# Ten convolved tiles of an input projection in wide products, with the scaling of two latents moved behind them

**Profile.** One profiled execution on the slowest core, in us unless ns is written; L12 is line 12 of the kernel. 1 busy time (PEld: TensorE's weight loads), 2 busy tenths in 40 slices (PEclk: granted clock), 3 DMA queues, 4 the chain that ended last, 5 costly groups with the idle time before them and its releaser, 6 DMA issues.

```text
span 1170.2 us, 17906 instructions
## 1 busy us (share of the span) xinstructions
PE 1156.5 (99%) x6507; PEld 1009.3 (86%) x6507; DVE 893.9 (76%) x1246; ACT 663.5 (57%) x880; POOL 41.6 (4%) x41
## 2 busy tenths in 40 slices
PE   8999999999999999999999999999999999999997
PEld 8789998998888888888888888888888888888885
DVE  6976897887966778776786777777787777777777
ACT  6746665677655576455545645554554555454455
POOL 0000038000000000000000000000000000000000
PEclk9999999999999999999999999999999999999999
DMA  9876767444856456675857676575757566575751
GB/s 353 257 184 169 212 161 194 123 144 167 266 186 193 160 144 180 192 203 159 223 182 193 184 206 180 174 195 169 217 182 210 179 197 191 160 205 179 216 181 72
DMA packets 303060, 220.66 MB, mean 189 GB/s; under 512 B 11036, under 2 KB 263720, under 8 KB 302120
## 3 DMA queue, kind: packets, MB, share of 16 engines
q1 hardware_dynamic: 302728, 219.41, 63.9%
q10 hardware_dynamic: 288, 0.66, 0.1%
HBM read 217.94 MB, written 2.11 MB: 188 GB/s over the span
## 4 chain that ended last, share of the span: by engine, by line
PE 95%; DVE 2%; DMA 2%; ACT 1%; issue 0%; SPq 0%; DVEq 0%; ACTq 0%
PE bank L1541 33%; PE bank L1547 18%; PE bank L1513 10%; PE bank L1514 10%; PE bank L1515 10%; PE bank L1516 2%; PE bank L1517 2%; PE bank L1518 2%; DMA raw<-in_cross_wkv_dram 2%; PE bank L1628 1%; PE bank L1659 1%; PE bank L1570 1%; PE bank L1579 1%; PE bank L1581 1%; PE bank L1592 1%; PE bank L1638 1%
## 5 line engine op out<-in xcount | busy, mean ns | idle before, releaser
L901 DVE TENSOR_TENSOR lo<-raw,hi 128x2048 fp32r<-128x2048 f32 x195 | 446.5, 2290 | 112.2 <-ACT hi L450 102.9
L450 ACT CAST hi<-raw 128x2048 fp32r<-128x2048 f32 x194 | 369.9, 1913 | 96.0 <-PE bank L1515 89.2
L1541 PE MATMUL bank<-ux,hi 128*128 128x512 f32 x1760 | 422.9, 392 | 1.3 <-DVE ux L953 1.2
L1541 PEld LDWEIGHTS bank<-ux,hi 128*128 128x128 f32 x1760 | 323.8, 188 | 66.2 <-DVE ux L953 3.1
L1547 PEld LDWEIGHTS bank<-ux,lo 128*128 128x128 f32 x1760 | 225.6, 191 | 9.3 <-issue 0.9
L1547 PE MATMUL bank<-ux,lo 128*128 128x256 f32 x1760 | 230.1, 283 | 0.0
L1513 PE MATMUL bank<-hi,ch 128*128 128x512 f32 x462 | 180.7, 391 | 0.0
L1514 PE MATMUL bank<-lo,ch 128*128 128x512 f32 x462 | 179.5, 389 | 0.0
L1515 PE MATMUL bank<-hi,cl 128*128 128x512 f32 x462 | 179.5, 388 | 0.0
L855 ACT COPY arena<-bank 128x256 f32<-128x256 f32 x88 | 32.8, 372 | 195.3 <-PE bank L1547 195.2
L1419 DVE SCALAR_TENSOR_TENSOR arena<-arena,vecs 128x255 f32<-128x255 f32 (+1 forms) x176 | 85.2, 484 | 24.4 <-DVE arena L1419 3.6
(11 more groups left out here) (265 smaller groups left out, 1020.3 us busy)
## 6 DMA issues: line engine op xcount, KB each, us to landing
raw<-in_ffn_w_up_dram SPq DMA_DIRECT2D x88, 1024.0 KB, 5.9
raw<-in_ffn_w_down_dram SPq DMA_DIRECT2D x44, 1024.0 KB, 5.1
raw<-in_w_in_dram SPq DMA_DIRECT2D x28, 1024.0 KB, 5.7
raw<-in_w_out_dram SPq DMA_DIRECT2D x16, 1024.0 KB, 5.1
raw<-in_cross_wkv_dram SPq DMA_DIRECT2D x7, 1024.0 KB, 11.9
raw<-in_cross_wq_dram SPq DMA_DIRECT2D x4, 1024.0 KB, 5.4
raw<-in_cross_wo_dram SPq DMA_DIRECT2D x4, 1024.0 KB, 5.0
arena<-x_rows_dram SPq DMA_DIRECT2D x2, 1024.0 KB, 14.3
```

What stands on the lines that cost most here:

```text
L450: a.mark(act.copy(hi[:, n % RING, :], raw[:, n % RING, :]), S("hi_ready"))
L901: d.mark(dve.tensor_tensor(lo[:, n % RING, :], raw[:, n % RING, :], hi[:, n % RING, :].bitcast(F32), ALU.subtract), S("lo_ready"))
L1541: pe.matmul(bank[b][:, :], hi[:, s, k * P:(k + 1) * P], ux[:, k, :, :].rearrange("p a b -> p (a b)"), start=(k == 0), stop=False)
```

**Old kernel.**

- time, median of 3 runs: 1173.38 us (1171.46 to 1173.42)
- the profiled execution's own time: 1171.99 us
- its span: 1170.2 us
- TensorE (PE) busy: 1156.5 us (99%)
- VectorE (DVE) busy: 893.9 us (76%)
- ScalarE (ACT) busy: 663.5 us (57%)
- the chain that ended last, by engine: PE 95%, DVE 2%, DMA 2%, ACT 1%
- granted clock of TensorE: 0.998

**Computes.**

```python
u = rmsnorm(h, norm_mix)
proj = u @ w_in                          # 2048 x 3660 columns
p_mla, p_ssm, p_swa = jnp.split(proj, [MLA_COLS, MLA_COLS + SSM_COLS], axis=-1)
# MLA: two latents, each normed before its up-projection
c_q, c_kv, k_r = jnp.split(p_mla, [512, 768], axis=-1)
q  = rmsnorm(c_q, q_norm) @ w_uq
kv = rmsnorm(c_kv, kv_norm) @ w_ukv
# SSD: 1280 columns are convolved over time, then split in x, B and C
z, xbc, dt_raw = jnp.split(p_ssm, [768, 768 + 1280], axis=-1)
xbc = silu(causal_dwconv(xbc, conv_w, conv_b))      # 4 taps
w = (C @ B^T) * lmat * dt                # the SSD weights, per head
y_diag = w @ x
```

**Patch.** The ten convolved tiles are made by `wide_product`. For each, ScalarE copies the upper half of the bank into `convraw` (`conv_low`), VectorE adds the lower half to it (`conv_sum`), and the convolution's first tap is then taken from `convraw` (before, from the bank). The taps and SiLU of a tile come one tile later in the engines' lists. A bank is free once `conv_sum` has run, where before it was free after ScalarE's two reads. VectorE's `feature_scale` of both latents (a reciprocal, four refining steps and a product each) and the clearing of the `swa_key` pads move behind the last convolved tile; `feature_hi` (ScalarE) and `feature_lo` (VectorE) of the latents move accordingly.

```diff
+            def conv_low(n):
+
+                wait_product(n)
+                a.mark(act.copy(convraw[:, n % RING, :], bank[n % 3][:, T:2 * T]), S("low_taken"))
+
             def conv_first(n):
 
                 c = n - N_XBC
-                wait_product(n)
-                if c >= RING:
-                    act.wait_ge(S("xbc_ready").sem, c - RING + 1)
-                a.mark(act.activation(convacc[:, n % RING, :], bank[n % 3][:, 0:T], ACT.Identity,
+                act.wait_ge(S("tile_summed").sem, summed(n))
+                a.mark(act.activation(convacc[:, n % RING, :], convraw[:, n % RING, :], ACT.Identity,
                                       scale=vecs[:, V_CW + 30 + c:V_CW + 31 + c], bias=vecs[:, V_CB + c:V_CB + c + 1]), S("conv_first"))
-                a.mark(act.copy(convraw[:, n % RING, :], bank[n % 3][:, 0:T]), S("tile_taken"))
...
-                if n == 24:
-                    feature_hi("cq", cq_raw, 4, ch, V_CQ)
                 if n in (22, 23, 24):
                     take_x_tok(n - 22)
-                conv_first(n)
                 if n > N_XBC:
+                    conv_first(n - 1)
+                conv_low(n)
+                if n > N_XBC + 1:
+                    conv_silu(n - 2)
+                if n == N_QKV - 1:
+                    conv_first(n)
                     conv_silu(n - 1)
             for n in range(N_QKV, N_QKV + 6):
                 split(n + 2)
                 if n == N_QKV:
                     conv_silu(n - 1)
                 if n == N_QKV + 1:
+                    feature_hi("cq", cq_raw, 4, ch, V_CQ)
+                if n == N_QKV + 3:
                     feature_hi("ckv", cq_raw[:, 4:6, :], 2, ch[:, 4:6, :], V_CKV)
...
+            def conv_sum(n):
+
+                dve.wait_ge(S("low_taken").sem, summed(n))
+                d.mark(dve.tensor_tensor(convraw[:, n % RING, :], bank[n % 3][:, 0:T], convraw[:, n % RING, :], ALU.add), S("tile_summed"))
+
             def conv_rest(n):
 
                 c = n - N_XBC
-                dve.wait_ge(S("tile_taken").sem, TAKEN_XBC + c + 1)
+                dve.wait_ge(S("conv_first").sem, c + 1)
...
-                if n == 23:
-                    feature_scale("cq", cq_raw[:, 0:4, :], 4, rtmp_a)
-                conv_rest(n)
-                if n == 24:
-                    feature_scale("ckv", cq_raw[:, 4:6, :], 2, rtmp_b)
-                    for g in range(2):
-                        for half in range(2):
-                            ins = dve.memset(swa_key[g][half][64 - 64 * half:128 - 64 * half, :], 0.0)
-                            d.mark(ins, S("pads_ready") if g and half else step)
-
+                conv_sum(n)
+                if n > N_XBC:
+                    conv_rest(n - 1)
+                if n == N_QKV - 1:
+                    conv_rest(n)
             split(N_QKV + 2)
-            feature_lo("cq", cq_raw, 4, ch, cl, V_CQ)
+            feature_scale("cq", cq_raw[:, 0:4, :], 4, rtmp_a)
             for g in range(2):
                 dve.wait_ge(S("cb_done").sem, g + 1)
                 go(dve.tensor_tensor(cbm[:, g, :], bank[6 + g][:, 0:384], tab[:, C_CAUSAL:C_CAUSAL + 384], ALU.mult), S("cb_masked"))
             sum_halves(N_QKV)
             split(N_QKV + 3)
+            feature_scale("ckv", cq_raw[:, 4:6, :], 2, rtmp_b)
+            for g in range(2):
+                for half in range(2):
+                    ins = dve.memset(swa_key[g][half][64 - 64 * half:128 - 64 * half, :], 0.0)
+                    d.mark(ins, S("pads_ready") if g and half else step)
...
                 split(n + 2)
+                if n == N_SSD:
+                    feature_lo("cq", cq_raw, 4, ch, cl, V_CQ)
                 if n < N_SSD + 6:
                     for h in (2 * (n - N_SSD), 2 * (n - N_SSD) + 1):
                         ssd_weigh(h)
                 if N_SSD < n <= N_SSD + 6:
                     take_y(n - N_SSD - 1)
-                if n == N_SSD + 1:
+                if n == N_SSD + 2:
                     feature_lo("ckv", cq_raw[:, 4:6, :], 2, ch[:, 4:6, :], cl[:, 4:6, :], V_CKV)
...
             def w_in_tile(n, mid=None):
-                if N_KRDT <= n - 3 < N_QKV:
-                    pe.wait_ge(S("tile_taken").sem, TAKEN_XBC + n - 3 - N_KRDT)
+                if n - 3 == N_KRDT:
+                    pe.wait_ge(S("tile_taken").sem, TAKEN_XBC)
                 else:
                     pe.wait_ge(S("tile_summed").sem, summed(n - 3))
-                if n < N_QKV:
-                    ready(n)
-                    tile_product(n, n % 3, mid=mid)
-                else:
-                    wide_product(n, n % 3, mid=mid)
+                wide_product(n, n % 3, mid=mid)
```

More of the change, by code:

```diff
@@ L2052 @@
 TAKEN_XBC = 1
-TAKEN_U = TAKEN_XBC + 10
+TAKEN_U = TAKEN_XBC
 N_SSD = 27
@@ L2058, in summed @@
 def summed(n):
-    return n - N_CQ + 1 - (11 if n > N_KRDT else 0) - (4 if n >= N_ZB else 0)
+    return n - N_CQ + 1 - (1 if n > N_KRDT else 0) - (4 if n >= N_ZB else 0)
 def z_bank(n):
```

**Predicted.** The prediction took TensorE's own pace and the waits created by the change as the bound, chiefly VectorE's lateness with tile 28's first SSD weights: 1173.4 + 3.2 us for TensorE's later resumption = 1176.6 us, range 1173.2 to 1179.2.

**After the run.** About level: a run takes 0.36% more time than it did.

The changed kernel takes 1176.80 us (median of 7 runs, 1175.38 to 1177.89); the kernel before, measured beside it, takes 1172.59 us (7 runs, 1171.46 to 1173.42). The ratio is 1.0036, with a 95% interval of 1.0025 to 1.0048: slower by 4.2 us, clear of noise. The profiled execution has a span of 1173.6 us, against 1170.2 us.

The account below looks back on a forecast made before the run.

Parts of the forecast that it names:

- The tiles were forecast to give back: Ten convolved tiles on TensorE: wide form 5.57 us a tile against 5.7 us narrow, about 1.5 us given back.
- VectorE was forecast to need 25.9 us: VectorE ahead of the first SSD weights: 27.8 us less a 2.35 us split plus one sum; weights at about 181.5 us.
- TensorE was forecast to stand for nearly 5 us: Tile 28, before the first SSD products: TensorE arrives at about 176.9 us and waits nearly 5 us for the weights.
- resume 3.2 us later than before: Tile 28: after the wait for the first SSD weights, TensorE goes on about 3.2 us later than before.
- the sum: The forecast's total for the whole kernel: 1173.4 + 3.2 = 1176.6 us.
- nothing behind the wait gives time back: Behind tile 28's wait: no slack returns the 3.2 us, as GpSimd's next work starts from these products.
- The forecast's way to the other side: VectorE uses earlier gaps better, weights before 177 us, 1.5 us remain: 1171.7 us; faster by over 0.2% had chance 0.10.

**Why the prediction was right, and what it left out.**

The change made the kernel 4.2 us slower (1172.6 to 1176.8 us). The main cause is a new wait of TensorE, in the middle of tile 28, for the first SSD weights: VectorE makes them, and its list between the last convolved tile and those weights had become too long. The trace after has TensorE idle there for 4.45 us; before, it had no wait in that stretch. Two smaller terms go with it: 1.62 us lost behind the wait, most of it by a lower clock, and 1.89 us gained by the tiles.

- The tiles were forecast to give back about 1.5 us; the trace shows 1.89 us, so the term was right in kind and low in size. The forecast took 0.119 us for a product of 256 columns from 153 products in 18 us; that quotient is 0.118 us and would have given back only 0.8 us. From start to start the trace before has 0.120 us (40 of them from 151.74 to 156.54 us), 5.76 us a narrow tile against 5.57 us a wide one.
- VectorE was forecast to need 25.9 us from the last convolved tile's sum to the end of the weights, because it can't use its time ahead of that tile for the scalings any more: right. The trace shows 26.2 us (154.45 to 180.63 us), and VectorE was busy for the whole of TensorE's wait.
- TensorE was forecast to stand for nearly 5 us and to resume 3.2 us later than before: the trace has 4.52 us, and 4.52 - 1.89 = 2.6 us. Tile 28 takes the weights of two heads; the forecast counted to the end of both (180.63 us in the trace), but TensorE goes on once the first head's are done (179.97 us). With the second scaling, the pads and a latent's low halves put behind the weights, and the ten sums kept, that wait went and the kernel took 1172.37 us (kernel before: 1172.25 us on that chip).
- The move is enough to make the wait: the narrow tiles, with the scalings moved as here, took 1176.11 us and waited 2.69 us at the same instruction. The wide tiles with the scalings in their old places took 1175.28 us and waited 3.69 us elsewhere, ahead of the products of B and C, for the last convolved tile. The two costs don't add: what each did was to take time that VectorE didn't have.
- The term that the sum lacked: what happens behind the wait, above all TensorE's clock. The granted clock was 0.55 and then 0.70 over 4.7 us, and the same products took 1.62 us longer than before the change. With the wait filled by 20 products that nothing reads, the clock stayed at 1.00, the same first product started at the same time (180.11 against 180.12 us) and tile 29 began 1.38 us earlier: some 1.4 of the 1.62 us belong to the clock. The ratios to the kernel before, 1.0024 with the wait filled and 1.0036 without, differ by as much, but their intervals overlap. The Trainium skill, in "TensorE: Matmul & The Clock Gate" (Part 1, on the clock gate), says that the array falls to half its clock after it stood idle and comes back when busy again; the traces here agree, with 0.50 of full clock over 3 us behind the wait of 2.69 us.
- So the forecast of 1176.6 us came so near to 1176.8 us partly by luck: it put 3.2 us on a time before of 1173.4 us, and measured were 4.2 us on 1172.6 us. The delay of the first SSD product was put 0.6 us too high, the 1.6 us behind the wait were left out, and the higher starting time made up for most of the rest.
- That nothing behind the wait gives time back was right: tile 29 began 3.30 us later than before, the wide products of tile 33 3.31 us later (213.55 against 210.24 us), and the span of the profiled execution is 3.4 us longer.
- The forecast's way to the other side was that 1.5 us would remain if the weights came in time, for 1171.7 us (by its own terms 1173.4 - 1.5 = 1171.9 us). It did not hold when it was made so: with the second scaling behind the first weights, these were in time, and the 1.9 us of the tiles went to a wait of 1.84 us at tile 31, again for weights, where the kernel before had had 1.9 us to spare.

**What to carry to other kernels.**

Where two engines meet at several deadlines, a faster stage on one brings all later deadlines forward; list the slack of each of them, not of the first alone. Moving work behind a point where its engine must wait for another takes away the time in which that work was hidden, even if the engine's sum of work stays the same. A new wait of a few microseconds on TensorE is to be booked with the products at the low clock behind it: here some 1.4 us behind a wait of 4.45 us. The clock fell behind the waits of 2.69 and 3.69 us as well, and not behind one of 1.84 us.

**What was not expected of the hardware.**

The clock did not follow each idle stretch in the same way. With the second scaling behind the first weights, the wait of 1.84 us at tile 31 left the granted clock at 1.00 in the stretches behind it:

```profile
197.90:199.30 1.40, 1.30 (x12) 1.22 (x12) 1.40 (x5) 0.70 (x2) 0.36 (x1) 1.00 0.56 155
199.30:201.30 2.00, 2.00 (x18) 1.93 (x17) 2.00 (x1) 0.00 (x0) 2.00 (x2) 1.00 0.90 231
```

With the scalings moved and the tiles left narrow, the wait of 2.69 us was followed by 1.5 us at 0.92 and then 3 us at 0.50. There the clock fell after TensorE had begun to work again, so the slow products need not be the first ones behind the wait.
